# A mixture-of-experts layer: gate/up weights in transfers of 2 MB in place of 4 MB

### What does this kernel compute?

```python
logits = jnp.dot(t, w_router) + b_router
top_vals, top_idx = lax.top_k(logits, TOP_K)          # 4 of 32
gates = jax.nn.softmax(top_vals, axis=-1)
combine = jnp.sum(jax.nn.one_hot(top_idx, N_EXPERTS) * gates[..., None], axis=1)
for e in range(N_EXPERTS):
    gu = jnp.dot(t, w_gu[e]) + b_gu[e]                # w_gu[e]: 1024 x 2048, 8 MB
    gate = jnp.minimum(gu[:, :D_EXPERT], SWIGLU_LIMIT)
    lin = jnp.clip(gu[:, D_EXPERT:], -SWIGLU_LIMIT, SWIGLU_LIMIT)
    act = gate * jax.nn.sigmoid(SWIGLU_ALPHA * gate) * (lin + 1.0)
    y = jnp.dot(act, w_down[e]) + b_down[e]           # w_down[e]: 1024 x 1024, 4 MB
    out = out + combine[:, e:e + 1] * y
```

### What was edited?

Every gate/up load of the kernel now fills one buffer, 2 MB with 16 KB contiguous per partition, and counts up one of eight semaphores (two halves of a pair, four quarters of an expert), which all iterations share. TensorE waits once per buffer instead of once per two. SyncE waits for one buffer to be free instead of for the second of two. The special semaphores of the first and last iterations go away; the first gate/up quarter of one expert keeps its two 1 MB pieces.

```diff
--- before.py
+++ after.py
@@ -241,12 +241,7 @@
         x_loaded = [sem(f"x_loaded{b}") for b in range(DC // 2)]
         half_used = sem("half_used")
         half_unit, halves_loaded = sem("half_unit"), [sem(f"halves_loaded{r}") for r in range(2)]
-        early_loaded = sem("early_loaded")
-        gu_loaded = [[sem(f"gu_loaded{h}{u}") for u in range(2)] for h in range(2)]
-        second_loaded, third_loaded, fourth_loaded, last_loaded = (
-            [sem(f"second_loaded{k}") for k in range(GU_U)], [sem(f"third_loaded{k}") for k in range(GU_U)],
-            [sem(f"fourth_loaded{k}") for k in range(GU_U)],
-            [sem(f"last_loaded{k}") for k in range(GU_U)])
+        gu_loaded = [[sem(f"gu_loaded{h}{k}") for k in range(GU_U)] for h in range(2)]
         down_loaded = [[sem(f"down_loaded{h}{u}") for u in range(DN_U)] for h in range(2)]
         piece_loaded = [sem(f"piece_loaded{v}") for v in range(2)]
         win_loaded = [[sem(f"win_loaded{h}{c}") for c in range(DC)] for h in range(2)]
@@ -356,16 +351,10 @@
                 sp.dma_start(wout[:, 2 * b:2 * b + 2, :], w_out[0, 2 * b * P:2 * (b + 1) * P, :].rearrange(
                     "(c p) n -> p c n", p=P)).then_inc(wout_loaded[b], 16)
 
-            def load_gu(e, u, s, half):
-
-                dst = raw[:, s:s + 2].rearrange("p b r n -> p (b r n)")
-                src = w_gu[0, bass.ds(e, 1), 4 * u * P:4 * (u + 1) * P, :].rearrange("a (p r) n -> p (a r n)", r=4)
-                sp.dma_start(dst, src).then_inc(gu_loaded[half][u], 16)
-
-            def load_gu_piece(e, k, s, loaded):
+            def load_gu(e, k, s, half):
 
                 src = w_gu[0, bass.ds(e, 1), 4 * (k // 2) * P:4 * (k // 2 + 1) * P, :].rearrange("a (p r) n -> p (a r) n", r=4)
-                sp.dma_start(raw[:, s], src[:, 2 * (k % 2):2 * (k % 2) + 2, :]).then_inc(loaded[k], 16)
+                sp.dma_start(raw[:, s], src[:, 2 * (k % 2):2 * (k % 2) + 2, :]).then_inc(gu_loaded[half][k], 16)
 
             def load_halves(e, s):
 
@@ -393,19 +382,20 @@
             sp.dma_start(wpool[:], w_pool[0].rearrange("g c d -> c g d")).then_inc(wpool_loaded, 16)
             sp.wait_ge(half_used, 1)
             load_gu(0, 0, 1, 0)
+            load_gu(0, 1, 2, 0)
             sp.wait_ge(win_used, 1)
             first_rows = w_gu[0, 0:1, 4 * P:8 * P, :].rearrange("a (p r) n -> p (a r) n", r=4)
-            sp.dma_start(raw[:, 3], first_rows[:, 0:2, :]).then_inc(gu_loaded[0][1], 16)
+            sp.dma_start(raw[:, 3], first_rows[:, 0:2, :]).then_inc(gu_loaded[0][2], 16)
             load_down(0, 1, 0, down_loaded[0])
             sp.wait_ge(attended, 4)
-            load_gu_piece(1, 1, 5, second_loaded)
+            load_gu(1, 1, 5, 1)
             sp.wait_ge(ypool_done, 1)
-            load_gu_piece(1, 0, 4, second_loaded)
+            load_gu(1, 0, 4, 1)
             sp.wait_ge(half_projected, 1)
-            sp.dma_start(early[:], first_rows[:, 2:4, :]).then_inc(early_loaded, 16)
-            load_gu_piece(1, 3, 7, second_loaded)
+            sp.dma_start(early[:], first_rows[:, 2:4, :]).then_inc(gu_loaded[0][3], 16)
+            load_gu(1, 3, 7, 1)
             sp.wait_ge(projected, 3)
-            load_gu_piece(1, 2, 6, second_loaded)
+            load_gu(1, 2, 6, 1)
             load_down(0, 0, 8, down_loaded[0])
             sp.wait_ge(logits, 2)
             sp.dma_start(bgu[:], b_gu[0]).then_inc(bgu_loaded, 16)
@@ -417,7 +407,7 @@
                 before = PRE_U + k - RAW
                 sp.wait_ge(unit_used, i * ITER_U + (before if isinstance(i, int) and i == 0 and before < 4 else before + 1))
 
-            def iteration(j, third, last=False, small=None, small_next=None):
+            def iteration(j, third, last=False):
                 i = number(j, third)
                 a = pair_of(i) * 2
                 nxt = pair_of(i + 1) * 2
@@ -425,17 +415,12 @@
                 def at_(k):
                     return buffer(j, third, k)
 
-                def gate_up(e, first, half, loaded):
-                    if loaded is not None:
-                        if j is None and half == 0:
-                            load_halves(e, at_(first))
-                        for k in range(j is None and half == 0, GU_U):
-                            free(i, first + k)
-                            load_gu_piece(e, k, at_(first + k), loaded)
-                    else:
-                        for u in range(2):
-                            free(i, first + 2 * u + 1)
-                            load_gu(e, u, at_(first + 2 * u), half)
+                def gate_up(e, first, half):
+                    if j is None and half == 0:
+                        load_halves(e, at_(first))
+                    for k in range(j is None and half == 0, GU_U):
+                        free(i, first + k)
+                        load_gu(e, k, at_(first + k), half)
 
                 def down(e, u, k, loaded):
                     free(i, k)
@@ -446,7 +431,7 @@
                     down(a, 1, k + 1, down_loaded[0])
                 k += DN_U
                 if not last:
-                    gate_up(nxt, k, 0, small)
+                    gate_up(nxt, k, 0)
                     k += GU_U
                 if last:
                     for u in range(DN_U):
@@ -456,10 +441,10 @@
                     for u in range(DN_U):
                         down(a + 1, u, k + u, down_loaded[1])
                 if not last:
-                    gate_up(nxt + 1, ITER_U, 1, small_next)
+                    gate_up(nxt + 1, ITER_U, 1)
                     down(nxt, 0, ITER_U + GU_U, down_loaded[0])
 
-            iteration(None, 0, small=third_loaded, small_next=fourth_loaded)
+            iteration(None, 0)
             sp.wait_ge(bdown_zeroed, 1)
             for h in range(2):
                 sp.dma_start(bdown[h * SLOTS:h * SLOTS + E, :], b_down[0, :, h * 512:(h + 1) * 512]).then_inc(bdown_loaded, 16)
@@ -469,7 +454,7 @@
                 for third in range(3):
                     iteration(j, third)
             iteration(triples, 0)
-            iteration(triples, 1, small_next=last_loaded)
+            iteration(triples, 1)
             iteration(triples, 2, last=True)
             sp.wait_ge(unit_used, number(triples, 2) * ITER_U + PRE_U)
             sp.dma_start(gfin[:], g_final.rearrange("(a n) -> a n", a=1).broadcast_to([P, D])).then_inc(gfin_loaded, 16)
@@ -1289,15 +1274,12 @@
                                  disp[:, t, :, :], start=t == 0, stop=t == TT - 1)
                 ins.then_inc(gathered, 1)
 
-            def gu_unit(half, c, s, count, pieces=None):
+            def gu_unit(half, c, s, count, halves=False):
                 r = c % 2
-                if pieces is third_loaded and c < 2:
+                if halves and c < 2:
                     pe.wait_ge(halves_loaded[r], 16)
-                elif pieces is not None:
-                    if r == 0:
-                        pe.wait_ge(pieces[c // 2], 16)
-                elif c % 4 == 0:
-                    pe.wait_ge(gu_loaded[half][c // 4], count * 16)
+                elif r == 0:
+                    pe.wait_ge(gu_loaded[half][c // 2], count * 16)
                 for b in range(2):
                     for h in range(2):
                         col = h * FE + b * 512
@@ -1341,13 +1323,11 @@
 
             for c in range(DC):
                 pe.wait_ge(xT_ready, c // 4 + 1)
-                if c == 6:
-                    pe.wait_ge(early_loaded, 16)
                 ins = gu_unit(0, c, None if c >= 6 else 1 + c // 2, 1)
                 if c == 0:
                     ins.then_inc(half_unit, 1)
             for c in range(2):
-                gu_unit(1, c, buffer(None, 0, 0), 0, second_loaded)
+                gu_unit(1, c, buffer(None, 0, 0), 1)
             pe.wait_ge(comb_ready, 1)
             for t in range(TT):
                 ins = pe.transpose(ps[:, 4, t * P:(t + 1) * P], comb2[:, t, :], c_("ident"))
@@ -1357,11 +1337,11 @@
             pe.wait_ge(biasT_ready, 4)
             triples = pe.snap(pe.value_load(further[0:1, 0:1], min_val=0, max_val=MORE) + 4)
 
-            def iteration(j, third, last, first=False, biases=False, pieces=None):
+            def iteration(j, third, last, first=False, biases=False):
                 i = number(j, third)
                 for k in range(DC):
                     if not (first and k < 2):
-                        gu_unit(1, k, buffer(j, third, k // 2), i - 1, pieces)
+                        gu_unit(1, k, buffer(j, third, k // 2), i + 1)
                     if k == (2 if first else 1):
                         pe.wait_ge(gate_clipped, i * 2 + 1)
                         pe.wait_ge(up_clipped, i * 2 + 1)
@@ -1405,7 +1385,7 @@
                 gap = GU_U if last else 0
                 if not last:
                     for k in range(DC):
-                        gu_unit(0, k, buffer(j, third, 6 + k // 2), i + 1, third_loaded if first else None)
```

(7 more changed lines are left out.)

### Where does the old version spend its time?

One profiled execution on the slowest core, in us unless ns is written; L12 is line 12 of the kernel. 1 busy time (PEld: TensorE's weight loads), 2 busy tenths in 40 slices (PEclk: granted clock), 3 DMA queues, 4 the chain that ended last, 5 costly groups with the idle time before them and its releaser, 6 DMA issues.

```text
span 1015.3 us, 11590 instructions
## 1 busy us (share of the span) xinstructions
PE 957.4 (94%) x4807; PEld 416.8 (41%) x4807; DVE 286.4 (28%) x542; ACT 134.3 (13%) x215; POOL 10.2 (1%) x16
## 2 busy tenths in 40 slices
PE   8999999999998998989899898989899898999996
PEld 8978343434342432424243242424234342434332
DVE  5964522213121222122122112212211311222123
ACT  6825100000000010000001000000100000010002
POOL 0030000000000000000000000000000000000000
PEclk9999999999999998999999999999989998999998
DMA  9789999999999999999999999999999999999994
GB/s 322 274 374 378 387 424 423 427 429 427 430 431 430 431 432 431 425 430 429 432 431 434 431 428 426 431 432 434 432 432 429 426 429 431 434 432 432 421 424 197
DMA packets 28871, 419.63 MB, mean 413 GB/s; under 512 B 4276, under 2 KB 5960, under 8 KB 10888
## 3 DMA queue, kind: packets, MB, share of 16 engines
q1 hardware_dynamic: 28800, 419.16, 97.7%
q10 hardware_dynamic: 40, 0.01, 0.0%
HBM read 418.11 MB, written 1.05 MB: 413 GB/s over the span
## 4 chain that ended last, share of the span: by engine, by line
PE 57%; DMA 40%; DVE 2%; issue 0%; ACT 0%; SPq 0%; DVEq 0%
PE ps L1050 54%; DMA raw<-in_w_gu 37%; DMA raw<-in_w_down 4%; PE ps L1328 1%; PE ps L1383 1%; DVE woutl L774 1%; DVE biased L973 0%; PE ps L1057 0%; DMA cst<-in_consts 0%; PE ps L1225 0%; DVE acc L1029 0%; DVE outs L1032 0%; DVE uT L763 0%; DVE prT L796 0%; ACT junk L695 0%
## 5 line engine op out<-in xcount | busy, mean ns | idle before, releaser
L1050 PE MATMUL ps<-raw,xT 128*64 128x512 f32 x2032 | 472.2, 616 | 43.4 <-DMA raw<-in_w_gu 42.9
L1050 PEld LDWEIGHTS ps<-raw,xT 128*64 128x64 f32 x2032 | 143.2, 141 | 343.5 <-issue 282.7
L1050 PE MATMUL ps<-raw,actT 128*64 128x512 f32 x1024 | 232.3, 596 | 1.5 <-DMA raw<-in_w_down 1.3
L1050 PEld LDWEIGHTS ps<-raw,actT 128*64 128x64 f32 x1024 | 70.5, 137 | 135.3 <-issue 129.4
L973 DVE TENSOR_TENSOR biased<-ps,biasT 128x1024 f32<-128x1024 f32 x32 | 39.2, 1225 | 294.8 <-PE ps L1328 294.8
L651 ACT ACTIVATE gu<-ps 128x1024 f32<-128x1024 f32 x32 | 32.8, 1025 | 526.0 <-PE ps L1050 526.0
L990 DVE TENSOR_TENSOR acc<-ps,acc 128x512 f32<-128x512 f32 x60 | 38.8, 686 | 176.3 <-PE ps L1050 176.3
L874 DVE TENSOR_TENSOR xT<-ps,gT 128x512 f32<-128x512 f32 x32 | 22.1, 692 | 166.1 <-PE ps L1050 165.9
L1050 PE MATMUL ps<-ysc,dispT 64*128 64x512 f32 x256 | 65.5, 613 | 0.0
L1050 PEld LDWEIGHTS ps<-disp,h 128*128 128x128 f32 x512 | 58.4, 192 | 12.4 <-issue 12.2
L1050 PE MATMUL ps<-disp,h 128*128 128x128 f32 x512 | 61.7, 278 | 0.2 <-DVE disp L868 0.2
(11 more groups left out here) (163 smaller groups left out, 434.3 us busy)
## 6 DMA issues: line engine op xcount, KB each, us to landing
raw<-in_w_gu SPq DMA_DIRECT2D x55, 4096.0 KB, 33.4
raw<-in_w_down SPq DMA_DIRECT2D x62, 2048.0 KB, 31.4
raw<-in_w_gu SPq DMA_DIRECT2D x16, 2048.0 KB, 11.4
win<-in_w_in SPq DMA_DIRECT2D x15, 512.0 KB, 12.2
wout<-in_w_out SPq DMA_DIRECT2D x4, 1024.0 KB, 9.2
raw<-in_w_down SPq DMA_DIRECT2D x4, 1024.0 KB, 36.6
early<-in_w_gu SPq DMA_DIRECT2D x1, 2048.0 KB, 10.0
raw<-in_w_gu SPq DMA_DIRECT2D x2, 1024.0 KB, 6.0
```

The source lines that it names most:

```text
L1050: return pe.matmul(out_, lhsT, rhs, start=start, stop=stop, skip_group_check=shared)
```

### How fast was the old version?

| | |
|---|---|
| time, median of 3 runs | 1017.98 us (1017.87 to 1018.01) |
| profiled execution: its own time / its span | 1017.21 us / 1015.3 us |
| TensorE busy | 957.4 us (94%) |
| VectorE / ScalarE busy | 286.4 us (28%) / 134.3 us (13%) |
| moved by DMA | 419.63 MB, mean 413 GB/s, 28871 packets |
| GB/s in slices 6 to 10 of 40 (25.4 us each, from 127 us) | 424, 423, 427, 429, 427 |
| chain that ended last | PE 57%, DMA 40%, DVE 2% |
| TensorE idle before its gate/up matmuls, until a gate/up transfer | 42.9 us |
| the same, down matmuls and down transfers | 1.3 us |
| gate/up transfers of 4 MB / 2 MB into the ring | 55 / 16, issue to landing 33.4 us / 11.4 us (medians) |

### Faster or slower?

Run time stayed within half a per cent, up by 0.35%.

| | before | after |
|---|---|---|
| time, median of 7 runs | 1018.01 us (1017.52 to 1019.05) | 1021.53 us (1020.74 to 1023.52) |
| profiled execution: its own time / its span | 1017.21 / 1015.3 us | 1020.74 / 1019.0 us |
| ratio after / before | | 1.0035, 95% interval 1.0024 to 1.0047 |
| TensorE busy / mean granted clock | 957.4 us / 0.977 | 948.3 us / 0.998 |
| DMA packets, bytes | 28871, 419.63 MB | 36793, 419.64 MB |

The account below looks back on a forecast made before the run. The prediction took the weight stream to bound the kernel, with no gain from earlier issue or start; added packets gave 1018.0 + 3.7 = 1021.7 us. It predicted 1021.5 us, 8 times in 10 between 1017 and 1027 us.

Parts of the forecast that it names:

- The bound: Steady stage: the weight stream sets the period, 58.45 us at 431 GB/s for 25.2 MB, and the change removes no byte.
- the earlier issue: Gate/up loads: a 2 MB half issued about 5 us earlier shortens no path, as about 15 MB are already in flight.
- TensorE's earlier start: Gate/up matmuls: starting on the first half shortens no path; 4 us of slack per period only get split over more waits.
- The cost: Weight stream, 190 to 940 us: added packets cost about 0.5% over 750 us, adding 3.7 us.
- the one stretch in which 2 MB transfers already ran: 930 to 987 us, kernel before: 2 MB gate/up transfers run in part, 428 GB/s against 431, 0.7% less.
- the 36 more packets per engine: Per period: halves have 288 packets against 144 per transfer, some 576 more, 36 per DMA engine.
- The way to the other side: 127 to 178 us: free 16 KB packets and closed gaps lift 424 and 423 GB/s to 431, near 1015.5 us; faster 0.12.

### Why was the prediction right?

**The main cause.** Halving the contiguous run that a partition receives, from 32 KB to 16 KB, doubles the row packets of the gate/up weights, and each more costs its DMA engine about 9 ns. The kernel is bound by its weight stream, so 32 more per engine and pair of experts make the period 0.28 us longer (58.45 to 58.73 us), and the kernel 3.5 us (1018.0 to 1021.5 us). With the transfers left at 4 MB and only their runs cut to 16 KB (the rows then meet the wrong activations, while bytes, matmuls and waits stay) the kernel took 1021.9 us against 1017.6, no less than the 1021.5 us of the changed kernel, which has the same row packets and the finer waits as well; with the transfers halved or quartered and the runs left at 32 KB it took 1017.95 and 1017.66 us. So the packets carry all of the loss, and the number of transfers, their semaphores and the finer waits none of it that can be measured.

**The bound was read rightly.** The prediction took 58.45 us at 431 GB/s, which is the 25.2 MB of two experts, as proof that the period is transfer time, and added that the rate was the same 431 GB/s while TensorE still had work in hand. After the change the rate fell there too, to 428 GB/s, with TensorE busy all the time; a new wait could not have done that.

**That the earlier issue would gain nothing held.** The first half of each 4 MB may now be issued one buffer's use earlier, by the prediction about 5 us. The median time from issue to landing of the gate/up transfers grew by 5.1 us, from 33.4 to 38.5 us: the transfer stands longer in a queue that never was empty.

**That TensorE's earlier start would gain nothing held.** Its idle time per period went from one wait of 4.2 us to several of at most 1.5 us; the sum for gate/up and down matmuls went from 44.2 to 55.0 us, for the matmuls themselves became faster (below) and the weights came no sooner.

**The cost was of the right size, by a slightly wrong account.** The prediction took about 0.5% from the one stretch in which 2 MB transfers already ran, 428 GB/s against 431, guessed down from 0.7% for what diluted and what worsened it. Over 750 us that gave 3.7 us; measured were 3.5, and 0.48% per period (58.73 / 58.45). But that stretch was weak evidence, and that it pointed to the right size is in part luck. Between 940 and 960 us, inside it, the kernel before moved 423 GB/s, less than the 426 of the changed kernel with its 16 KB packets throughout, so something other than the row packets lowered it there; which, no run shows. And the rate of the kernel before swings between 417 and 441 GB/s from one slice of 15 us to the next, many times the 3 GB/s that were read from it. And the 36 more packets per engine were counted as alike, 32 of rows and 4 small ones of the semaphores; the small ones cost nothing that shows. With each transfer of 4 MB split into four of 1 MB, all packets alike would have cost 1.2 us (a ratio of 1.0012), and that kernel took 1017.66 us against 1017.61 (1.0001, interval 0.9992 to 1.0010).

**The way to the other side did not open.** It had 16 KB packets cost nothing and the earlier issue close gaps, so that the slices at 424 and 423 GB/s (127 to 178 us) would rise to 431. They read 426 and 418 after the change. Both kernels have 16 KB packets in flight in those slices.

**The price of a packet.** It is 8.8 to 9.6 ns in three kernels. The Trainium skill states, on the page "DMA: Bandwidth & Descriptors", section "Why small descriptors are slow (HBM only)", that each packet has a fixed overhead of about 3 cycles inside the DMA engine; if these are cycles of the 850 MHz given in its section "Where 436 GB/s comes from", an estimate is 3.5 ns. The runs agree that there is a fixed price per packet, but it is 9 ns here, and it still shows between 32 KB and 16 KB; why it is larger, no run shows. The section "Anatomy of one DMA — SWDGE (gpsimd) path" of the same page calls the semaphore write essentially free (it speaks of another way of issuing than this kernel's), and the runs with two and four transfers agree.

### What carries over to other kernels?

When a stretch is bound by its DMA stream, count the row packets per DMA engine, not the transfers: a packet costs about 9 ns, here 0.7% of the 1.2 us in which an engine moves 32 KB at its share of 431 GB/s, and halving the run doubles that share. A transfer can be split across partitions with the run length kept: two or four parts cost nothing measurable here. That gives no finer waits, though, as TensorE's matmuls (128x512 weights in the trace) read all 128 partitions and must wait for all parts; finer waits by shorter runs cost the packets. Less work on TensorE is worth nothing in such a stretch; what counts is GB/s while the DMA engines are busy all the time.

### What was not expected: TensorE's clock rose, and it gained nothing

The mean granted clock went from 0.977 to 0.998, and TensorE's busy time from 957.4 to 948.3 us, in the slower kernel. The timeline of TensorE shows why (start in us, length in us, operation and count, in brackets the idle time ahead of it). Before the change:

```profile
561.58 5.35 PE L1050 MATMUL ps<-raw,xT 128*64 128x512 f32 x16 [4.19 <-DMA raw<-in_w_gu]
...
593.86 13.95 PE L1050 MATMUL ps<-raw,xT 128*64 128x512 f32 x64
```

After it:

```profile
539.39 3.65 PE L1035 MATMUL ps<-raw,xT 128*64 128x512 f32 x16 [0.43 <-DMA raw<-in_w_gu]
544.29 3.65 PE L1035 MATMUL ps<-raw,xT 128*64 128x512 f32 x16 [1.24 <-DMA raw<-in_w_gu]
549.28 3.65 PE L1035 MATMUL ps<-raw,actT 128*64 128x512 f32 x16 [1.34 <-DMA raw<-in_w_down]
...
558.97 3.65 PE L1035 MATMUL ps<-raw,xT 128*64 128x512 f32 x16 [1.24 <-DMA raw<-in_w_gu]
```

Before, a wait of 4.19 us was followed by 16 matmuls that took 5.35 us, with a granted clock of 0.68 over them, and after them it was 1.00 again. Most periods look like this one; where the wait was only 2.87 us, the 16 matmuls took 3.65 us. After, the same slack came in several pieces of at most 1.5 us, and 16 matmuls behind a wait of 1.24 or 1.34 us took 3.65 us, at a granted clock of 1.00. The slowest single gate/up matmul of the kernel before was recorded at 1116 ns, against a usual 592, near the ratio of the two levels of the clock (1.2 and 2.4 GHz). So the finer waits save 5.35 - 3.65 = 1.7 us of matmul time in such a period, and TensorE then idles the longer. That this reached the end nowhere is seen in the pair with equal packets: 4 MB transfers with 16 KB runs kept the clock at 0.976 and took 1021.89 us, the change had 0.998 and took 1021.53 us, well inside the spread of the runs. The Trainium skill says on the page "Trainium Kernel Development and Optimization", section "Performance Expectations", that matmul busy time is a bad metric for how close a kernel is to its limit, because matmuls are pipelined. Here it misled for another reason, the clock: it fell by 9 us while the time rose by 3.5.
